# The mLSTM gates as 16 more columns of the first z group, turned to rows tile by tile

### Which function is being tuned?

```python
h = x * (1 + sc1) + sh1
z = h @ w_in
qa, ka, va, qm, km, vm, om, gm, ug, vg = jnp.split(z, splits, axis=-1)
...
gates = gm.reshape(B, T, 4, M_HEADS) + gate_b
h_f, st_f = mlstm_scan(q, k, v, gates[:, :, 0], log_sigmoid(gates[:, :, 1]), state_f)
h_b, st_b = mlstm_scan(flip(q), flip(k), flip(v), flip(gates[:, :, 2]), flip(log_sigmoid(gates[:, :, 3])), state_b)
...
# in a step of the scan:
b = jnp.cumsum(fc, axis=-1)
logw = jnp.where(mask, b[..., :, None] - b[..., None, :] + ic[..., None, :], -jnp.inf)
m_t = jnp.maximum(b + m[..., None], jnp.max(logw, axis=-1))
```

### What does the change do?

The 16 gate columns now stand directly behind the 256 of the first z group, whose products get 272 columns. ScalarE copies a tile's 16 gate columns into a cleared 128x128 tile `gt` (three of them in turn), at offsets 0, 32, 64 and 96, and TensorE transposes that tile into rows, one tile behind the products. GpSimd clears `gt` once a layer. `gates` and its 72 products a layer go. In layer 1 the z group starts where the gates did and uses banks 3 and 4. The last gate rows are read behind the first tile of the second group, and the logarithms are taken behind its second tile.

```diff
+        gt = region(a_z + 11456, a_wt2)("gt", [3, P])
...
-        G_BANKS = ((2, 2, 2), (4, 5, 6))
+        G_BANK, FIRST_BANK = (2, 5), (0, 3)
...
                     pool.wait_ge(S["xT_ps"], 2 * NT * L + NT)
                     own(pool)
+                pool.memset(gt[:], 0.0).then_inc(S["gt_zero"], 1)
                 pool.dma_start(selc[:], consts[:, C_SEL:C_SEL + 2 * MH]).then_inc(S["ml_ld"], 16)
...
-                    act.wait_ge(S["g_ps"], 3 * L + g + 1)
-                    act.activation(ri[:, g * GRP:(g + 1) * GRP], ps[0:ROWS, G_BANKS[L][g], 0:GRP], ACT.Identity, bias=rcon[:, 0:1])
-                    act.activation(rf[:, g * GRP:(g + 1) * GRP], ps[64:64 + ROWS, G_BANKS[L][g], 0:GRP], ACT.Identity,
+                    act.wait_ge(S["gt_tp"], NT * L + 3 * g + 3)
+                    act.activation(ri[:, g * GRP:(g + 1) * GRP], ps[0:ROWS, G_BANK[L], 0:GRP], ACT.Identity, bias=rcon[:, 0:1])
+                    act.activation(rf[:, g * GRP:(g + 1) * GRP], ps[64:64 + ROWS, G_BANK[L], 0:GRP], ACT.Identity,
                                    bias=rcon[:, 1:2]).then_inc(S["gr_done"], 1)
...
                     if L and t % 3 == 0:
                         act.wait_ge(y_st[t // 3], 16 * 3 * L)
-                    for g in range(3) if L and t == 3 else ():
-                        gate_rows(g)
-                    z_tile(L, 0, t, z[:, t, ZUG:ZUG + 256], ps[:, t % 2, 0:256])
+                    bank = FIRST_BANK[L] + t % 2
+                    act.wait_ge(S["z_ps"], START + 45 * L + t + 1)
+                    if t == 0:
+                        act.wait_ge(S["gt_zero"], L + 1)
+                    if t > 2:
+                        act.wait_ge(S["gt_tp"], NT * L + t - 2)
+                    four = lambda ap, n: ap.rearrange("p (a b c) -> p a b c", a=2, b=2, c=n)[:, :, :, 0:MH]
+                    act.copy(four(gt[:, t % 3], 32), four(ps[:, bank, 256:256 + 4 * MH], MH)).then_inc(S["gt_done"], 1)
+                    z_tile(L, 0, t, z[:, t, ZUG:ZUG + 256], ps[:, bank, 0:256])
                     if not L and t + 3 < NT:
                         modulated_first(t + 3)
-                    if not L and t in (2, 5, NT - 1):
-                        gate_rows(t // 3)
-
-                act.wait_ge(S["abs_row"], L + 1)
-                act.activation(r_b[:], r_b[:], ACT.Exp, scale=-1.0)
-                act.drain()
-                act.activation(r_b[:], r_b[:], ACT.Ln, bias=1.0).then_inc(S["act_row"], 1)
+                    if t in (3, 6):
+                        gate_rows(t // 3 - 1)
+
+                def log_rows():
+
+                    act.wait_ge(S["abs_row"], L + 1)
+                    act.activation(r_b[:], r_b[:], ACT.Exp, scale=-1.0)
+                    act.drain()
+                    act.activation(r_b[:], r_b[:], ACT.Ln, bias=1.0).then_inc(S["act_row"], 1)
 
                 for t in range(NT):
                     if t == NT - 1:
                         turn(1)
                     z_tile(L, 1, t, z[:, t, 0:W], ps[:, (1 + t) % 2, :])
+                    if t == 0:
+                        gate_rows(2)
+                    if t == 1:
+                        log_rows()
...
-                def gates(g):
-
-                    pe.wait_ge(S["h_done"], START + 2 * NT * L + 3 * g + 3)
-                    if not L and g:
-                        pe.wait_ge(S["gr_done"], g)
-                    a = slice(g * GRP, (g + 1) * GRP)
-                    for k in range(KT):
-                        if L and g == 0:
-                            pe.wait_ge(S["w_lo_done"], slot(L, 0, k) + 1)
-                        mm = product(ps[:, G_BANKS[L][g], 0:GRP], w_hi[:, k, 256:384], w_lo[:, k, 256:384], hi[:, k, a], lo[:, k, a],
-                                     k == 0, k == KT - 1)
-                    mm.then_inc(S["g_ps"], 1)
+                def gates_row(t):
+
+                    pe.wait_ge(S["gt_done"], NT * L + t + 1)
+                    if t % 3 == 0 and t:
+                        pe.wait_ge(S["gr_done"], 3 * L + t // 3)
+                    pe.transpose(ps[:, G_BANK[L], t % 3 * P:(t % 3 + 1) * P], gt[:, t % 3], ident[:]).then_inc(S["gt_tp"], 1)
...
-                    for g in range(3):
-                        gates(g)
...
-                        dense(L, c, t, bank, W if c else 256, (c or not L) and t == 0, t == NT - 1, S["z_ps"])
+                        dense(L, c, t, bank, W if c else 256 + 4 * MH, t == 0, t == NT - 1, S["z_ps"])
+                        if 1 <= x <= NT:
+                            gates_row(x - 1)
...
-                            if t in (2, 5):
-                                gates(t // 3)
```

More of the change, by code:

```diff
@@ L364, in build @@
             xT_ps hf_done hi_done h_done row_ld
-            z_ps z_done g_ps
+            z_ps z_done gt_zero gt_done gt_tp
             gr_done act_row dve_row abs_row kv_in kv_rs q_in q_rs rt_ps row_free ml_ld cs_ld ml_zero cs_ready
@@ L2040, in _ @@
                         bank = x % 2 if s_ < 0 else 1 if s_ < NT or not t else t % 2
[L2041 to L2046, removed]
+                        if not (L or c) and t + 2 < NT:
+                            first_turned(t + 2)
+                        if not c:
+                            bank = FIRST_BANK[L] + t % 2
+                            pe.wait_ge(S["h_done"], START + 2 * NT * L + t + 1)
                         pe.wait_ge(S["z_done"], START + 45 * L + x - (1 if s_ < 1 or s_ > NT + 2 else 0))
@@ L2366, in layout @@
     first[:, :, 0:256] = ug
-    for kind, at in ((0, 256), (2, 256 + 32), (1, 256 + 64), (3, 256 + 96)):
-        first[:, :, at:at + MH] = gm[:, :, kind * MH:(kind + 1) * MH]
+    for i, kind in enumerate((0, 2, 1, 3)):
+        first[:, :, 256 + i * MH:256 + (i + 1) * MH] = gm[:, :, kind * MH:(kind + 1) * MH]
     slots = np.zeros((NL * GROUPS * SLOTS, P, W), f)
```

### What did one profiled run look like?

One profiled execution on the slowest core, in us unless ns is written; L12 is line 12 of the kernel. 1 busy time (PEld: TensorE's weight loads), 2 busy tenths in 40 slices (PEclk: granted clock), 3 DMA queues, 4 the chain that ended last, 5 costly groups with the idle time before them and its releaser, 6 DMA issues.

```text
span 3149.4 us, 43665 instructions
## 1 busy us (share of the span) xinstructions
PE 3009.5 (96%) x16241; PEld 2511.0 (80%) x16241; DVE 1922.3 (61%) x3490; ACT 995.6 (32%) x1914; POOL 402.7 (13%) x581
## 2 busy tenths in 40 slices
PE   6999989999999999999979998999989999999998
PEld 5888845567998899988978886555778999899997
DVE  4547777755776677766565577676466444544447
ACT  3323344535321112211443233455261221222212
POOL 1012333311000000000020033343010000000002
PEclk9999989999999999999989998999999999999999
DMA  7341210012232223222021112100211110111111
GB/s 293 101 134 37 77 61 0 0 29 78 73 94 68 80 81 108 92 69 92 30 98 56 32 48 82 40 0 27 71 41 54 41 54 28 54 39 43 49 33 74
DMA packets 93847, 201.46 MB, mean 64 GB/s; under 512 B 12433, under 2 KB 13089, under 8 KB 93025
## 3 DMA queue, kind: packets, MB, share of 16 engines
q1 hardware_dynamic: 78240, 151.76, 15.0%
q0 software_dynamic: 15424, 47.25, 4.3%
HBM read 181.88 MB, written 17.08 MB: 63 GB/s over the span
## 4 chain that ended last, share of the span: by engine, by line
PE 62%; issue 25%; DVE 7%; DMA 2%; ACT 2%; DVEq 1%; POOL 1%; POOLq 0%; ACTq 0%; SPq 0%
PE ps L1885 14%; PE ps L1888 14%; PE ps L1889 14%; PE ps L2139 6%; PE ps L2110 3%; PE ps L2129 2%; PE ps L2130 2%; DVE nm L1555 1%; DMA w_raw<-in_w_slots 1%; PE ps L2024 1%; DVE w_lo L511 1%; DMA modw<-in_w_mod 1%; PE ps L1867 1%; PE ps L2099 1%; PE ps L1981 1%
## 5 line engine op out<-in xcount | busy, mean ns | idle before, releaser
L1885 PE MATMUL ps<-hi,w_hi 128*128 128x384 f32 x1584 | 534.7, 338 | 10.7 <-DVE lo L1190 4.9
L1889 PE MATMUL ps<-hi,w_lo 128*128 128x384 f32 x1584 | 532.9, 336 | 0.0
L1888 PE MATMUL ps<-lo,w_hi 128*128 128x384 f32 x1584 | 532.9, 336 | 0.0
L506 ACT CAST w_hi<-w_raw 128x512 fp32r<-128x512 f32 x368 | 215.6, 619 | 751.8 <-PE ps L1885 684.9
L1885 PE MATMUL ps<-w_hi,hi 128*128 128x512 f32 (+1 forms) x1008 | 390.3, 387 | 10.3 <-DVE lo L1190 4.4
L1888 PE MATMUL ps<-w_lo,hi 128*128 128x512 f32 (+1 forms) x1008 | 381.8, 379 | 0.0
L1889 PE MATMUL ps<-w_hi,lo 128*128 128x512 f32 (+1 forms) x1008 | 381.7, 379 | 0.0
L1714 DVE TENSOR_TENSOR ps<-ps,gate 128x512 f32<-128x512 f32 x288 | 201.0, 698 | 241.1 <-PE ps L1889 240.9
L1885 PE MATMUL ps<-w_hi,f_hi 128*128 128x512 f32 x864 | 336.6, 390 | 0.0
L1889 PE MATMUL ps<-w_hi,f_lo 128*128 128x512 f32 x864 | 336.5, 389 | 0.0
L1888 PE MATMUL ps<-w_lo,f_hi 128*128 128x512 f32 x864 | 336.4, 389 | 0.0
(11 more groups left out here) (311 smaller groups left out, 4776.6 us busy)
## 6 DMA issues: line engine op xcount, KB each, us to landing
w_raw<-in_w_slots SPq DMA_DIRECT2D x368, 256.0 KB, 3.2
w_raw<-in_m_slots SPq DMA_DIRECT2D x160, 256.0 KB, 2.9
out<-xr POOLq DMA_DIRECT2D x18, 512.0 KB, 3.2
modw<-in_w_mod SPq DMA_DIRECT2D x4, 2048.0 KB, 15.2
acc<-in_x_in SPq DMA_DIRECT2D x3, 1536.0 KB, 17.2
zq_dram<-stg POOLq DMA_DIRECT2D x18, 256.0 KB, 2.4
xr<-in_x_in POOLq DMA_DIRECT2D x2, 2304.0 KB, 9.3
xr<-out POOLq DMA_DIRECT2D x2, 2304.0 KB, 9.8
```

What stands on the lines that cost most here:

```text
L506: act.copy(w_hi[:, j, :], w_raw[:, j % RAW, :]).then_inc(S["w_hi_done"], 1)
L1885: mm = pe.matmul(out, a_hi, b_hi, start=first, stop=False)
L1888: pe.matmul(out, a_hi, b_lo, start=False, stop=False)
L1889: return pe.matmul(out, a_lo, b_hi, start=False, stop=last)
```

### How long did it take before?

| | |
|---|---|
| time, median of 3 runs | 3152.87 us |
| the profiled execution: its time, its span | 3151.15 us, 3149.4 us |
| TensorE matmuls busy | 3009.5 us (96%) |
| VectorE, ScalarE, GpSimd busy | 1922.3 us (61%), 995.6 us (32%), 402.7 us (13%) |
| granted TensorE clock, mean | 0.974 |
| first z group and gates, layer 0 | about 48 to 98 us |
| gates of layer 1; its first z group | 1614 to 1633 us; 1633 to 1659 us |

### What was expected?

The prediction took TensorE to bound both stretches, with the time saved returned to work that ends later. Layer 0 at -4 us and layer 1 at +5.5 us sum to +1.5 us: 3154.4 us, range 3149 to 3160.

### Did it help?

The kernel needs nearly the same time, 0.21% more.

The changed kernel took 3159.60 us (median of 8 runs, 3157.67 to 3163.79) against 3152.77 us (8 runs), a ratio of 1.0021 with a 95% interval of 1.0012 to 1.0030. It is 6.8 us slower, although TensorE is 15.6 us less busy.

A forecast was written before the change was run, and what follows sets the result against it.

The forecast's parts named there:

- The work saved: Both layers, TensorE: gate products of 12.5 us a layer go, 2.7 us a layer is added; 19.6 us less busy time.
- Layer 1, said to lose 5.5 us: First z group of layer 1: ends near 1664 us against 1659.4 before, and late logarithms add about 1 us.
- The stand for the clearing: Layer 1: TensorE does two tiles, then stands from about 1621 to 1640 us until GpSimd has cleared the gate tile.
- the half clock behind it: Layer 1, after TensorE's idle time: the next seven tiles lose about 1.5 us to the half clock.
- The late logarithms: Layer 1: logarithms taken later add about 1 us before the gate columns are turned.
- Layer 0, said to gain 4 us: Layer 0: TensorE reaches the second z group about 9 us earlier, but only about 4 us of that stay.
- The timing of the chain: Layer 0: second tile ready at about 101.2 us, logarithms end at 105.5 against 109.4, then 21.0 us to the modulation row.
- The way to the other side: Layer 1: clearing early enough not to hold TensorE gains some 9 us, kernel about 3140 us; faster was given 0.14.

### Why was the prediction near, and where its sum failed?

The prediction said that the kernel would stay about where it was, +1.5 us (3154.4 us, with 3149 to 3160 as the range): layer 0 would gain 4 us and layer 1 lose 5.5, because in both TensorE would hand the saved time back in waits. It took 3159.6 us, 6.8 us more than before. That the number fell into the range is in part luck: four of the eight runs lay above 3160. The slowdown of 0.21% (0.12% to 0.30%) is at the border between "within 0.2%", which was given a chance of 0.71, and "slower", given 0.15.

**The main cause.** The change takes 15.6 us of busy time from TensorE, and none of it shortens the kernel, because in both layers TensorE then stands idle for work that did not move forward with it. In layer 1 it stands 17.0 us until GpSimd, behind nine output stores, has cleared the tile into which the gate columns are copied. In layer 0 the logarithms of the gates now come behind the second tile of the second z group and no longer ahead of that group's copies, the serial row chain behind them ends late, and TensorE stands 6.1 us and then runs at half clock. With the clearing and three small loads issued before the last stores, the kernel took 0.9991 of the time before instead of 1.0021; with the logarithms also one tile earlier, 0.9968, which is 9.2 us faster than before.

**The work saved: right.** The prediction took 12.5 us a layer for the gate products that go, and 2.7 us a layer for 16 more columns in each product of the first z group and nine transposes. Products with 272 columns start 0.1265 us apart, against 0.120 with 256 before, which gives the foreseen 0.16 us a tile. (The tile length of 2.8 us that it used is in none of the rows it names; the copies of those tiles came 2.8 to 2.9 us apart.) The sum was 19.6 us less work, and TensorE is 15.6 us less busy; but busy time counts half-clock stretches at their longer length, and the two in layer 0 described below alone add 5.8 us. That the wider products or the transposes eat the gain is ruled out: the kernel that keeps all of them and mends only the waits is 9.2 us faster than before.

**Layer 1, said to lose 5.5 us: right in mechanism and nearly in size.** The stand for the clearing was foreseen at about 19 us and measured 17.0; the half clock behind it was put at 1.5 us and lasted from 1642.2 to 1647.2 us, which costs 2.5. From the first weight cast of the layer to the second tile of the second z group it took 71.9 us instead of 65.7, a loss of 6.2. With the tile cleared early it took 65.7 again, and with the loads early too, 60.6. The late logarithms, put at 1 us there, cost 0.5 us of wait.

**Layer 0, said to gain 4 us: the step that failed.** The timing of the chain was right. The second tile was foreseen at 101.2 us and its copy began at 101.79, and the modulation row came 3.5 us earlier than before against 3.9 foreseen. What was left out is the clock of TensorE after the stand. It ran at half from 127 to 131.7 us, which costs about 2.4 us (4 us at 0.50 and one at 0.64), and again from 145.4 to 152.2 us, behind 36 small transposes of the row results, which costs about 3.4 us. So -3.5 + 2.4 + 3.4 = +2.3 us, and that is what the trace shows from the copy of the second z tile to the store of the first modulation gate: 131.5 us instead of 129.3. The half clock had been counted in layer 1, but not in layer 0, where the prediction itself had made a stand of some 5 to 6 us. The Trainium skill, "TensorE: Matmul & The Clock Gate", section "What's actually happening", says that the throttled state is the default and activity releases it; the trace agrees: 0.50 after the stand of 6.07 us, 1.00 before it. Only the 2.4 us are tied to the stand by the runs; that the 3.4 us come from the change is not shown (see what stays open).

The two measured losses are 2.3 + 6.2 = 8.5 us; the profiled executions differ by 6.2 us in span. Most of the rest is a clock drop that the kernel before had in layer 1, from 1700 to 1708 us (mean clock 0.79, so 1.7 us), and the kernel after had not. The kernel after also reached the first of these stretches 0.4 us earlier and was 0.3 us shorter between the two.

**What the runs add on layer 0.** The kernel before, with its gate products untouched and only the logarithms moved behind the second tile, took 7.2 us more (ratio 1.0022), with the same 6.1 us stand. The changed kernel with its logarithms one tile earlier stood 3.1 us and took about 5 us less than the changed kernel, though the intervals of these two just overlap. Their place is a cause by itself.

**The way to the other side, too optimistic.** The prediction said that with an early clearing layer 1 would gain 9 us and the kernel would take 3140 us. With the clearing alone early, the kernel was still slower than before (1.0011): the next waits were ScalarE's own earlier work (3.5 us) and the gate constants loaded behind the stores (6.2 us). With those loads early too, 4.4 us of waits stayed, and layer 1 took 5.1 us less than in the kernel before.

**What stays open.** Whether the second clock drop in layer 0 follows from the stand is not settled. It came in all four profiled kernels that stood 6.1 us, in one of two that stood 3.1 us, and not in the kernel before, which stood 1.0 us. But in layer 1 the clock fell behind the same transposes in three of the seven profiled kernels, the kernel before among them, and there TensorE had waited at most 0.8 us at a time in the 40 us before. So a drop needs no stand. The Trainium skill, "TensorE: Matmul & The Clock Gate", section "PE-mode transpose", says that transposes do not count as activity for the clock in the way matmuls do. That fits a drop right behind 36 of them, but the kernel before ran the same 36 in layer 0 at full clock and kept it, and no run here took them away.

### What carries over to other kernels?

Before work is taken from the busiest engine, list for the new start time every wait that the freed engine will meet, in order: here a clearing, then a load, then another engine's queue, each hidden by the work removed. A small preparation in a queue behind large stores is issued only when the stores are, so put it ahead of them; and the head of a long serial chain should move forward with the work that feeds it. A stand of TensorE costs its length and what the half clock behind it adds: here 2.5 us behind 17.0 us, 2.4 behind 6.1, and 1.4 in one execution and nothing in another behind 3.1.

### What was not expected of the hardware?

A clock drop came where TensorE was never idle: in the kernel after it was busy all of 135 to 152 us, and the granted clock still fell from 1.00 to 0.53 in the last 7 us. Such drops differ from one profiled execution to the next at the same place in the program. With the same code in layer 0, the changed kernel and the two that differ from it only in layer 1 lost 3.4, 3.4 and 1.7 us there, and took 131.5, 131.9 and 129.7 us for the stretch. The drops seen at this place cost 1.7 or 3.4 us each, in layer 1 1.7 us, about as much as the effects under study.
